# Every weight block from unit 32 on as split float32, the new SSM states on ScalarE and GpSimd, and a changed order of small steps

## The diff under test

- `SPLIT_BLOCKS`: units 32 to 41 and the seven units of the FFN that had three split blocks and a plain one have four split blocks. No plain block is left from unit 32 on.
- The new SSM states were added by VectorE out of PSUM. Now ScalarE copies the sums out of PSUM and GpSimd adds them; the transposes of the mixed rows wait for the copies.
- The constants are loaded behind unit 4 and no longer behind unit 2. The high part of unit 4 is made in two halves.
- On VectorE: the twelfth convolution (`conv_x(11)`) comes one unit earlier, the weighted rows one later, the low part of the first mixed half one earlier. The squares of y write to another buffer.

```diff
+STATE_SUMS = ((0, 3), (2, 0))
-SPLIT_BLOCKS = [0, 0, 0, 2] + [4] * 13 + [3] * 4 + [4] * 6 + [3] * 15 + [4, 4, 3] * 7 + [4] * 12
+SPLIT_BLOCKS = [0, 0, 0, 2] + [4] * 13 + [3] * 4 + [4] * 6 + [3] * 5 + [4] * 43
...
+IN_HALVES = END["a1"] + 1
+HI_DONE = [HI_COUNT[u] + (u >= IN_HALVES) for u in range(UNITS)]
...
-            unit(2)
+            for u in range(2, 5):
+                unit(u)
             load(consts[:, :], ins["consts"], "consts_landed")
-            for u in range(3, RAW):
+            for u in range(5, RAW):
                 unit(u)
...
+            def new_states(n):
+                h_old = (h_pre, h0)[n]
+                for g in range(2):
+                    hv = h_old[:, g * BANK:(g + 1) * BANK]
+                    pool.wait_ge(sem("h_decayed"), 2 * n + g + 1)
+                    pool.wait_ge(sem("h_summed"), 2 * n + g + 1)
+                    pool.tensor_tensor(hv, hv, tok[:, STATE_SUMS[n][g]], ALU.add).then_inc(sem("h_new"), 1)
...
-                act.activation(w_part(u, 0)[:, cols], raw(u)[:, cols], ACT.Copy).then_inc(w_hi, 1)
+                for cols in (slice(0, 2 * BANK), slice(2 * BANK, UB * BANK)) if u == IN_HALVES else (cols,):
+                    act.activation(w_part(u, 0)[:, cols], raw(u)[:, cols], ACT.Copy).then_inc(w_hi, 1)
...
+            def copy_sums(n):
+
+                for g in range(2):
+                    act.wait_ge(sem(("hp_sum", "hs_sum")[n]), g + 1)
+                    if n == 1 and g == 1:
+                        act.wait_ge(sem("h_new"), 1)
+                    act.activation(tok[:, STATE_SUMS[n][g]], (st, tr)[n][g], ACT.Copy).then_inc(sem("h_summed"), 1)
...
-                act.activation(xdt, yv, ACT.Square, accum_out=stat(SS_Y, R)).then_inc(sem("y_sq"), 1)
+                act.activation(tok[0:R, 2:4].rearrange("p a n -> p (a n)"), yv, ACT.Square, accum_out=stat(SS_Y, R))\
+                    .then_inc(sem("y_sq"), 1)
...
             def turn_mixed(h):
                 pe.wait_ge(sem("mixed"), h + 1)
-                pe.wait_ge(sem("h_new"), 4)
+                pe.wait_ge(sem("h_summed"), 4)
...
-            def new_states(n):
-                h_old, sums = ((h_pre, "hp_sum"), (h0, "hs_sum"))[n]
-                for g in range(2):
-                    hv = h_old[:, g * BANK:(g + 1) * BANK]
-                    dve.wait_ge(sem("h_decayed"), 2 * n + g + 1)
-                    dve.wait_ge(sem(sums), g + 1)
-                    dve.tensor_tensor(hv, hv, (st, tr)[n][g], ALU.add).then_inc(sem("h_new"), 1)
...
-                13: [lambda: x_weighted(2), lambda: x_weighted(3), lambda: conv_x(10)], 14: [lambda: conv_x(11)],
+                13: [lambda: x_weighted(2), lambda: x_weighted(3), lambda: conv_x(10), lambda: conv_x(11)],
...
-                27: [lambda: lo_of(br_f[:, 4:8], 4, "c_hi", 1, "c_lo")], 28: [y_rows, weighted_rows], 31: [split_y],
-                32: [lambda: new_states(0)], 33: [lambda: new_states(1), rstd_s],
+                27: [lambda: lo_of(br_f[:, 4:8], 4, "c_hi", 1, "c_lo")], 28: [y_rows], 29: [weighted_rows], 31: [split_y],
+                33: [rstd_s],
...
-            plan.setdefault(s1 - 1, []).insert(0, lambda: lo_of(by_block(tr[0], R), 0, "mx_hi", 1, "mx_lo"))
+            plan.setdefault(s1 - 2, []).insert(0, lambda: lo_of(by_block(tr[0], R), 0, "mx_hi", 1, "mx_lo"))
```

More of the change, by code:

```diff
@@ L326, in split_lo @@
             if SPLIT_BLOCKS[u]:
-                e.wait_ge(w_hi, HI_COUNT[u])
+                e.wait_ge(w_hi, HI_DONE[u])
                 cols = slice((UB - SPLIT_BLOCKS[u]) * BANK, UB * BANK)
@@ L516, in _ @@
             plan = {-2: [clear], 4: [hist_of_a], 5: [line_starts(0)], 6: [line_starts(1)], 9: [line_starts(2)],
-                    15: [seg_rhs], 16: [mask_c, mask_ws], 29: [lambda: decay_state(0)], 31: [lambda: decay_state(1)], 38: [line_f_starts], UNITS: [gain_first_half]}
+                    15: [seg_rhs], 16: [mask_c, mask_ws], 29: [lambda: decay_state(0)], 31: [lambda: decay_state(1)], 32: [lambda: new_states(0)], 33: [lambda: new_states(1)], 38: [line_f_starts], UNITS: [gain_first_half]}
             for u, n in TAPS_POOL.items():
@@ L906, in _ @@
                 24: [hi_gm], 26: [silu_c], 27: [lambda: gate(0, 4)],
-                30: [lambda: gate(4, 6), squares_y, root_y], 31: [hi_y], 37: [store_states, load_final_g],
+                30: [lambda: gate(4, 6), squares_y, root_y], 31: [hi_y], 32: [lambda: copy_sums(0)], 33: [lambda: copy_sums(1)], 37: [store_states, load_final_g],
                 END["ssm1"] - 1: [lambda: hi_mixed(0)], END["ssm1"] + 1: [lambda: hi_mixed(1)],
@@ L1011, in unit @@
                 if first_split < UB:
-                    pe.wait_ge(w_hi, HI_COUNT[u])
+                    pe.wait_ge(w_hi, HI_DONE[u] - (u == IN_HALVES))
                 for wp, xp in PASSES:
@@ L1018, in unit @@
                     for j, (name, k) in blocks[first_split:]:
+                        if u == IN_HALVES and (wp, xp) == PASSES[0] and j == UB // 2:
+                            pe.wait_ge(w_hi, HI_DONE[u])
                         if (wp, xp) == PASSES[0]:
```

## What the kernel has to compute

```python
proj = rmsnorm(x) @ w_in                       # 1024 -> 4624 columns: a1, a2, z, xbc, dt, u, v
y_a = silu(layernorm(causal_dwconv(a1 * sigmoid(a2)))) @ conf_w_out
y_ssd, new_h = ssd(x_heads, dt, a_neg, b, c, h_ssm)    # new_h = decay * h + sum_t dt_t x_t B_t^T
y_b = rmsnorm(y_ssd * silu(z)) @ ssm_w_out
y_c = (gelu(u) * chunk_spatial(layernorm(gelu(v)))) @ gmlp_w_out
gates = sigmoid(rmsnorm(x) @ w_gate + b_gate)          # 3 x 1024 columns
x = x + (gates[0] * y_a + gates[1] * y_b + gates[2] * y_c) @ w_o
up = rmsnorm(x) @ ffn_w_up                             # 1024 -> 2 x 2816
x = x + (silu(causal_dwconv(up[:, :2816])) * up[:, 2816:]) @ ffn_w_down
y = rmsnorm(x)
```

## The kernel as it stood

| engine | busy us of the span | share |
|---|---|---|
| TensorE matmul | 320.8 | 96% |
| VectorE | 271.2 | 81% |
| ScalarE | 225.4 | 68% |
| GpSimd | 62.5 | 19% |
| DMA | 86.04 MB, 259 GB/s | |

### Its profile

How to read it: one execution, slowest core, us unless ns; L and a number is a source line. 1 busy time by engine, 2 the same in 40 slices (tenths; PEclk the granted TensorE clock), 3 DMA queues, 4 the chain that set the end, 5 groups by cost and what they waited for, 6 DMA issues and landing times.

```text
span 332.8 us, 4072 instructions; the slowest of 8 cores (329.3 to 332.8 us)
## 1 busy us (share of the span) xinstructions
PE 320.8 (96%) x1461; PEld 209.3 (63%) x1461; DVE 271.2 (81%) x332; ACT 225.4 (68%) x314; POOL 62.5 (19%) x91
## 2 busy tenths in 40 slices
PE   8998999999999999899999999999999999999993
PEld 6533798998998765456655544545565555556562
DVE  1538979998596968699996998997789989899861
ACT  1467529227535797797499566555998899899652
POOL 1000079859881000600001500000000000000010
PEclk9999999997999999999999999999999999999999
DMA  7999999108005299989999987899999999999801
GB/s 173 279 332 325 245 352 335 48 10 245 2 2 216 77 311 247 343 329 321 307 326 341 335 323 266 264 338 265 317 328 329 357 339 341 350 343 341 297 10 34
DMA packets 14788, 86.04 MB, mean 259 GB/s; under 512 B 2620, under 2 KB 2964, under 8 KB 5353
## 3 DMA queue, kind: packets, MB, share of 16 engines
q1 hardware_dynamic: 13188, 82.35, 75.2%
q10 hardware_dynamic: 1579, 3.43, 3.4%
HBM read 84.16 MB, written 1.61 MB: 258 GB/s over the span
## 4 chain that ended last, share of the span: by engine, by line
PE 53%; DMA 12%; ACT 11%; DVE 10%; issue 6%; SPq 6%; ACTq 0%; DVEq 0%
PE ps L1027 33%; DMA w_raw<-in_weights 12%; PE ps L1053 10%; ACT w_hi_part L531 5%; SPq L370 5%; DVE w_lo L329 3%; PE ps L1007 3%; PE ps L1049 2%; PE ps L1067 2%; SPq L382 1%; PE ps L1171 1%; DVE cscr L1445 1%; DVE gates L1629 1%; DVE gates L1623 1%; ACT gates L788 1%
## 5 line engine op out<-in xcount | busy, mean ns | idle before, releaser
L329 DVE TENSOR_TENSOR w_lo<-w_raw,w_hi_part 128x2048 fp32r<-128x2048 f32 (+2 forms) x53 | 110.9, 2108 | 17.4 <-ACT w_hi_part L531 17.1
L531 ACT ACTIVATE w_hi_part<-w_raw 128x2048 fp32r<-128x2048 f32 (+2 forms) x53 | 91.9, 1748 | 24.9 <-DMA w_raw<-in_weights 14.8
L1027 PE MATMUL ps<-w_hi_part,xs_main 128*70 128x512 f32 (+1 forms) x198 | 55.1, 419 | 2.0 <-ACT tok L636 2.0
L1027 PE MATMUL ps<-w_hi_part,br 128*70 128x512 f32 x184 | 53.9, 429 | 0.0
L1027 PEld LDWEIGHTS ps<-w_hi_part,xs_main 128*70 128x70 f32 (+1 forms) x198 | 30.4, 158 | 19.1 <-issue 4.2
L1053 PE MATMUL ps<-xs_pre,w_hi_part 128*128 128x390 f32 x160 | 41.7, 342 | 0.0
L1027 PEld LDWEIGHTS ps<-w_hi_part,br 128*70 128x70 f32 x184 | 25.1, 140 | 21.5 <-issue 8.6
L1053 PEld LDWEIGHTS ps<-xs_pre,w_hi_part 128*128 128x128 f32 x160 | 29.4, 189 | 0.3
L444 POOL TENSOR_SCALAR tap_product<-line_a,params 128x100 f32<-128x100 f32 (+2 forms) x31 | 28.1, 907 | 2.9
L1053 PE MATMUL ps<-xs_pre,w_lo 128*128 128x390 f32 x80 | 27.2, 340 | 0.0
L1027 PE MATMUL ps<-w_lo,xs_main 128*70 128x512 f32 (+1 forms) x92 | 26.2, 405 | 0.2 <-DVE w_lo L329 0.2
(11 more groups left out here) (261 smaller groups left out, 503.9 us busy)
## 6 DMA issues: line engine op xcount, KB each, us to landing
w_raw<-in_weights SPq DMA_DIRECT2D x61, 1024.0 KB, 15.1
more_raw<-in_weights SPq DMA_DIRECT2D x12, 1024.0 KB, 13.9
work<-in_x_pre SPq DMA_DIRECT2D x2, 780.0 KB, 13.1
w_raw<-in_weights SPq DMA_DIRECT2D x4, 256.0 KB, 6.2
w_raw<-in_weights SPq DMA_DIRECT2D x2, 512.0 KB, 10.4
gates<-in_b_gate ACTq DMA_DIRECT2D x1, 840.0 KB
rows<-in_rows SPq DMA_DIRECT2D x1, 536.0 KB, 25.2
h_pre<-in_x_main SPq DMA_DIRECT2D x2, 256.0 KB, 4.6
```

Of the source, the lines that this page charges most:

```text
L329: e.tensor_tensor(w_part(u, 1)[:, cols], raw(u)[:, cols], w_part(u, 0)[:, cols].bitcast(F32), ALU.subtract).then_inc(w_lo_done, 1)
L531: act.activation(w_part(u, 0)[:, cols], raw(u)[:, cols], ACT.Copy).then_inc(w_hi, 1)
L1027: mm = pe.matmul(acc[ACC[name]][0:lhs.shape[-1]], lhs, w_part(u, wp)[:, j * BANK:(j + 1) * BANK], start=(k == 0 and (wp, xp) == PASSES[0] ...
```

## Timing with the edit

Run time went up by 0.81%.

The changed kernel took 338.2 us, the median of six runs (337.43 to 338.79), against 335.48 us before (six runs beside them). The ratio is 1.0081, with a 95% interval from 1.0062 to 1.0101: the change made the kernel slower by 0.8%.

The account below looks back on a forecast made before the run. TensorE was taken to bound the kernel from about 140 us. Gains of 1.6 us (units 32 to 41), 0.7 us (gate tile) and 0.5 us (rest), less 0.5 us, made 2.3 us: 333.0 us, range 330.0 to 336.3.

Parts of the forecast that it names:

- TensorE's own work sets the pace from about 140 us on: From about 140 us TensorE hardly ever idles and bounds the kernel, with VectorE and the weight stream close behind.
- VectorE runs some units ahead: Units 32 to 41: ten splits, each 0.52 us longer on VectorE, were to cost only about 0.5 us net.
- Seventeen blocks give TensorE 2.7 us: Units 32 to 41 and FFN: 17 plain blocks become split, each 0.16 us shorter on TensorE, 2.7 us in all.
- the 1.6 us of units 32 to 41: Part of TensorE's saving from split blocks, counted as 1.6 us of gain in units 32 to 41.
- The new states take 2.6 us off VectorE: Four new SSM states of 0.64 us each leave VectorE, 2.6 us against 8.8 us added by longer splits.
- Most of TensorE's 0.80 us wait for the gate tile comes back: Between 190 and 215 us: weighted rows move behind the last gate tile's reading, giving back 0.7 us of TensorE's idling.
- The earlier twelfth convolution may give some tenths: The twelfth convolution, placed earlier on VectorE, may give some tenths of a us by sparing TensorE waits.
- the later constants: Loading the constants later was to give nothing, as many bytes being still ahead of piece 7.
- In the FFN TensorE's 1.1 us are mostly lost: FFN: TensorE's 1.1 us gain is mostly lost, as transfers (3.1 us a unit against 2.79 us of matmuls) or VectorE hold it.
- VectorE falls behind and delays the mixing or the FFN by 4 us net: Strongest opposite case: VectorE, 6.2 us heavier, delays the mixing or FFN's convolutions by 4 us net, making 339.3 us.
- the terms forecast for the rest: Gains outside units 32 to 41: 0.7 us from the gate tile and 0.5 us from everything else.

## Review

### Why the prediction was wrong

The main cause of the slower time is that VectorE's low parts in units 32 to 41 became longer, ten times 0.52 us, in a stage that already went at VectorE's pace. I call it the mixing stage: from the first reading of the y products to the squares of x2, with the last gates, the branches' output products and most of `wo`. It grew from 45.7 us to 51.1 to 51.5 us. With VectorE's low parts shortened to three blocks there and all else as changed it took 45.8 us, and a core's span (the median over the cores at a granted clock above 0.95) went from 334.3 to 329.7 us. With the plain blocks put back in these units the stage took 45.1 us and the span was 328.65 us. With ScalarE's copies shortened in the same units the stage stayed at 51.1 to 51.5 us.

In the chain of the kernel before (start us, us, what), the work from 184.69 to 218.67 us is VectorE's but for 2.0 us of ScalarE's, down to the low part of a mixed half that TensorE waits for:

```profile
213.29 1.39 DVE w_lo L329
...
214.89 3.42 DVE w_lo L329 x2
218.30 0.37 DVE br L1534
...
218.72 1.61 PE ps L1027 x6
```

TensorE's waits in the stage before (engine, line, releaser: us in total, times, longest):

```profile
PE ps L1007 <- DVE gates L1602: 0.8, 1, 0.8
PE ps L1027 <- DVE br L1534: 0.4, 1, 0.4
```

Point by point, each step of the prediction first:

- TensorE's own work sets the pace from about 140 us on. This was read from its busy share, 24.20 of 25 us between 190 and 215 us. The reading missed that VectorE was at the limit too, as the chain above shows. TensorE's plain blocks filled the time that VectorE needed. Both engines were full; the one whose results the other waits for decides.
- VectorE runs some units ahead, so the ten longer splits of units 32 to 41 cost a net loss of about 0.5 us. This is the step that failed. Against the 1.6 us that TensorE was to gain there, that made a gain; the ten splits cost 5.65 us of span, both as the only change to the kernel before (331.1 to 336.75 us) and within the whole change. The lead is no reserve for the small steps: in these units each engine's program splits four units ahead and only then does the step of the present unit, in order. So the low part of y, the gates and the mixed halves come behind the longer splits, and TensorE waited for just these: 2.7, 1.4, 0.6 and 0.3 us on the slowest core, against 0.8 and 0.4 us before.
- Seventeen blocks give TensorE 2.7 us. A plain block takes 0.86 us and a split one 0.70 us; that is right, but the 1.6 us of units 32 to 41 were spent in waiting. With VectorE's low parts short, TensorE waited 2.3 us in the stage without plain blocks, and 0.7 us with them and ScalarE's copies short too: just 1.6 us less.
- The new states take 2.6 us off VectorE. Net it was about 1 us: GpSimd's additions took 2.3 to 2.5 us each where VectorE had needed 0.64 us, and beside them VectorE's instructions with two SBUF inputs took 1.5 us longer. With the states back on VectorE, and the splits as changed, the span was 334.45 us, against 334.3 us with them away, and the stage 51.8 us. The Trainium skill's page "GPSIMD Engine Reference", section "3.1 Elementwise — side-by-side cycle accounting", has GpSimd's float32 addition 1.96 times as long as VectorE's at 2048 elements; at 512 elements, with VectorE at work beside it and against a VectorE addition with one input in PSUM, this trace shows 2.3 / 0.64 = 3.6 times.
- Most of TensorE's 0.80 us wait for the gate tile comes back. It did: that wait is gone from the trace after, and it is still there, 0.8 us, where the ten splits were the only change.
- The earlier twelfth convolution may give some tenths. This term was too small. On all eight cores the first half of z is read 11.1 us after u in place of 13.5 us, and the 0.8 us wait of TensorE for a SiLU of the convolutions is gone. The first reading of the y products comes 47.9 us after that of z, before 47.0 us, so of the 2.4 us about 1.5 us reach the mixing stage, which begins at 181.7 us in place of 183.3 us. The convolution's place is the only edit in the stretch from u to z, but it was not run alone. Up to the reading of u nothing was won (122.7 us on the mean of the cores, 122.8 us before), as was said of the later constants.
- In the FFN TensorE's 1.1 us are mostly lost, as transfers or VectorE hold it. They were lost wholly: from the squares of x2 to those of the last half of the output the quickest core took 96.08 us, against 96.03 us before and 96.00 us with the ten splits as the only change, both with the seven plain blocks. But TensorE's waits there are for ScalarE's copies of the up-projection's tiles (L860): 0.5 to 1.2 us on the eight cores of the changed kernel, at most 0.6 us before. With the plain blocks back in units 32 to 41 and none in the FFN they were 0.9 to 2.3 us, and the stretch took 96.7 to 98.3 us. Between 240 and 265 us VectorE, ScalarE and the weight stream are all near full (23.90 and 23.87 of 25 us, 1.00); which of them makes those copies late I didn't separate.
- VectorE falls behind and delays the mixing or the FFN by 4 us net: this was named as the way to the other side. The mechanism is the one that came, in the mixing, with a net loss of 2.7 us. It was given too small a chance: its price, 5.2 us where VectorE had 1.65 of 25 us free, stood in the trace before.

Without the ten splits, the rest of the change gained 2.45 us of span (331.1 to 328.65 us). That this is near the 2.3 us forecast for the whole is luck: the terms forecast for the rest were 0.7 and 0.5 us, and the 1.6 us of units 32 to 41 are not in it.

The fall of the granted clock to 0.50 behind the wait is a consequence that costs little here. On the slowest core, 5.0 us of waits against 1.2 us before, less 1.6 us of matmuls, are 2.2 of the 5.7 us by which the stage grew; the clock's shares of 0.87, 0.50 and 0.95 in the three stretches of 5 us from 200 to 215 us lose 3.4 us more, an estimate from these rows. But that is time in which TensorE would have waited for VectorE: with the first wait filled by three extra matmuls the clock stayed at 1.00 up to 215 us on core 6, and the stage took 51.1 us and not 51.4 us, with a core's span of 334.15 us.

### What to carry to other kernels

When two engines are both near full in a stretch (here 24.20 and 23.35 of 25 us), a busy share does not say which of them a shift of work will cost: look at whose pieces fill the chain, and whose results the other waits for. In a program that does its work ahead before the small steps, in order, the lead protects the work done ahead and not the steps: here ten additions of 0.52 us lengthened the stage by 5.4 to 5.7 us. An experiment that shortens the work of one engine alone, with all waits kept, shows which engine it is: over 5 us of the stage came back with VectorE's work shortened, nothing with ScalarE's.

### What the runs showed of the hardware

- GpSimd's additions in SBUF drew out VectorE's instructions with two SBUF inputs beside them by 1.28 to 1.54 times (0.69 to 0.88 and 1.06 us, 2.29 to 3.26 us), and left one with a PSUM input at 0.68 us.
- A standstill of TensorE of 2.7 us was followed by a granted clock of 0.50 of full, its lower level of 1.2 GHz, between 205 and 210 us on core 4; on cores 0, 1 and 3 the same standstill left the clock at 1.00 up to 210 us, and it fell only behind the next wait. The five cores whose clock had fallen behind the first waited less for the gates (1.4 us against 2.5 us).
